# New addresses in SBUF for the buffers of a hybrid decoder layer: small vectors first, panels and w2 on multiples of 2048 bytes

## The chip, the cores and the metric

The kernel runs on the 8 cores of one Trainium2 chip. All cores run the same program on different rows, without talking to each other. The time is that of the slowest core, in microseconds (us) on the device. A profiled execution has a span for each core, from the first to the last instruction.

## The reference

The layer works on x of 1024 positions by 1024 features, in float32. Three sub-layers follow each other; each is modulated by shift, scale and gate vectors made from the conditioning vector c, and ends in a LayerNorm.

```
mods = silu(c) @ w_ada + b_ada                      # 9 vectors of 1024
u = h * (1 + sc1) + sh1
f = (silu(u @ w1) * (u @ w3)) @ w2                  # D_FF = 2816
h = LN(ALPHA * h + 0.5 * (1 + gt1) * f)
z = (h * (1 + sc2) + sh2) @ w_in + b_in             # q, k, v and pooling input, 1280 wide
y = concat(window attention with sinks, multi-scale pooling) @ w_out + b_out
h = LN(ALPHA * h + (1 + gt2) * y)
# third sub-layer: a second SwiGLU like the first, weights ffn2
```

## The kernel before

Each core owns one block of 128 positions (OWN) and also computes the block ahead of it (PREV) as far as attention and pooling need it. So ffn1 runs on two tiles of 128 rows, ffn2 on one.

Weights are streamed. The first two matrices of a feed-forward layer come as 11 **panels** of 128 partitions x 8 x 512 float32 (2 MB, 16384 bytes per partition), w2 as 11 blocks of 1 MB. Every product is made from three products of rounded halves: ScalarE writes the high half (`high`, `w_hi`, type fp32r), VectorE the low half (`low`, in place over `raw`; `w_lo`, in place over `w_raw`), and TensorE adds high x high, high x low and low x high. In a panel product (`panel_product`, lines L461 to L463) the panel is the streamed operand, 512 columns, and the activations `u_hi`, `u_lo` are the weights: 8 chunks x 3 = 24 matmuls. In `down` (L500 to L502) w2 is streamed: 2 column halves x 2 chunks x 3 = 12 matmuls of 512 columns in ffn1. ffn1 has 22 steps of one tile and one block; ffn2 has 11. Between them lie the input projection (panels ZA and ZB of 512 columns, ZC of 256), attention, pooling and the output projection.

All large loads are issued by SyncE (SP) in one order written out by hand, into 6 slots (`raw0` to `raw5`) for panels and for the matrix of the modulation vectors (`piece`, "ada", which VectorE multiplies and sums, L967), and 2 slots for w2. A load waits until its slot's earlier content has been used. The order of VectorE's work is also written out by hand, in a table of how many ada pieces go to which place.

Every SBUF buffer is placed by `at`, which hands out addresses one after another, rounded up to 32 bytes. The first address is 16512. Worked out from the sizes, in bytes per partition:

| buffer | before | modulo 256 | modulo 2048 | after | modulo 2048 |
|---|---|---|---|---|---|
| raw0, piece0, low0 (the next five 16384 apart) | 16512 | 128 | 128 | 18432 | 0 |
| high0, high1 | 114816, 131200 | 128 | 128 | 116736, 133120 | 0 |
| u_hi, u_lo | 147584, 155776 | 128 | 128 | 149504, 157696 | 0 |
| h, tmp, gate, c_row | from 163968 | 128 | 128 | from 165888 | 0 |
| gated | 184448 | 128 | 128 | 219136 | 0 |
| gt_hi0, gt_hi1, gt_lo0, gt_lo1 | from 186496 | 128 | 128, 1152 | from 221184 | 0, 1024 |
| tables | 190592 | 128 | 128 | 225280 | 0 |
| vec, mods, coef, keep, sinks, stats, small | from 192928 | mixed | mixed | from 16512 | mixed |
| w2_raw, w2_lo, w2_hi | from 194976 | 160 | 416 | from 186368 | 0 |
| z_own, q_t, k_t, window, w_pool (over w2) | from 194976 | 160 | 416 | from 186368 | 0 |
| z_prev, probs, pt, diff_t, b_in (over w2) | from 200096 | 160 | 1440 | from 191488 | 1024 |

Of the kernel before, what the change touches and what calls it, by code (L numbers as in the profile page):

```python
# [9 lines left out]
P = 128  # L10
D = 1024
S = 1024
KC = D // P
# [4 lines left out]
NH = 8  # L18
# [133 lines left out]
NV = 116  # L152

T_ID, T_OWN, T_OWN_T, T_PREV_T, T_ROPE, T_FLAG, T_NEG = 0, 128, 256, 384, 512, 576, 577
NT = 578
# [11 lines left out]
def layer(nc, t, o_out):  # L167
    f32, f32r, u32 = mybir.dt.float32, mybir.dt.float32r, mybir.dt.uint32
    ALU, ACT, AX = mybir.AluOpType, mybir.ActivationFunctionType, mybir.AxisListType
    cur = [(nc.sbuf_base + 31) // 32 * 32]  # L170

    def at(name, shape, dtype, offset=None):
        size = 4
        for x in shape[1:]:
            size *= x
        if offset is None:
            offset = cur[0]
            cur[0] += (size + 31) // 32 * 32
        return nc.alloc_sbuf_tensor_at(name, shape, dtype, offset=offset)


    raw_at = cur[0]
    raw = [at(f"raw{s}", [P, KC, H], f32) for s in range(RAW)]
    piece = [at(f"piece{s}", [P, GROUPS, D], f32, raw_at + s * KC * H * 4) for s in range(RAW)]
# [12 lines left out]
    c_one = tmp[0:1, :]  # L197

    g3_row, b3_row = (piece[SLOT[LAST_FREE]][0:1, i] for i in range(2))
    gated = at("gated", [P, 2, 2 * P], f32)  # L200

    gt_hi = [at(f"gt_hi{i}", [P, 2, P], f32r) for i in range(2)]
    gt_lo = [at(f"gt_lo{i}", [P, 2, P], f32r) for i in range(2)]
    tables = at("tables", [P, NT], f32)
    vec = at("vec", [P, NV], f32)
    ones = at("ones", [P, P], f32)
    mods = at("mods", [P, 9 * KC], f32)
    coef = at("coef", [P, 3, 2, KC], f32)
    keep = at("keep", [P, 2, 2, KC], f32)
    sinks = at("sinks", [P, 2 * NH], f32)  # L210
    stats = at("stats", [P, 18], f32)
    small = at("small", [P, 8 + 2 * 28 + KC], f32)
    warm = small[:, 5:6]
    mean_var, var_eps, half_pow, rstd = small[:, 0:2], small[:, 2:3], small[:, 3:4], small[:, 4:5]
    row_max, neg_max, sink_sh, sink_exp, row_sum, denom, recip = (
# [18 lines left out]
    w_pool = at("w_pool", [P, 4, P], f32)  # L234
    own_part = probs.rearrange("p t c n -> p (t c n)")
    cur[0] = max(cur[0], end)
    assert cur[0] <= nc.sbuf_usable_end, (cur[0], nc.sbuf_usable_end)
    ident = tables[:, T_ID:T_ID + P]
    z = (z_prev, z_own)
# [1117 lines left out]
```

## Time and profile before

| what | value |
|---|---|
| median of the 2 runs before | 419.98 us (419.25 to 420.71) |
| profiled execution, its own time | 419.41 us |
| span of its slowest core | 417.5 us (the cores: 412.7 to 417.5) |
| TensorE (PE) busy | 386.2 us, 93% |
| VectorE (DVE) busy | 322.8 us, 77% |
| ScalarE (ACT) busy | 201.6 us, 48% |
| moved by DMA | 120.06 MB, 288 GB/s over the span |

The engines run side by side, so their busy times do not add up to the span. The duration of a matmul in the records includes its way through the array, so that the durations of neighbours overlap; how fast TensorE goes is told by the distance between their starts. The granted clock (PEclk) is given as a share of 2.4 GHz.

### The profile page before, as it was taken

The numbers are of one execution on the slowest core, as the hardware profiler recorded it, in microseconds if no ns is written. First come the engines' busy times: TensorE is split into PE (matmuls) and PEld (weight loads), VectorE is DVE, ScalarE is ACT, GpSimd is POOL, SyncE is SP. The second block draws the span as 40 slices with busy tenths as digits, with TensorE's granted clock in tenths as the row PEclk, the third lists the DMA queues.
The fourth block names the chain that finished last, engine by engine and source line by source line (L and its number), as shares of the span: only waits on it lengthen the run. The fifth ranks groups of instructions, "written<-read, shape, count | busy, mean of one in ns | idle before, by whom it ended". The sixth has DMA issues, their size and how long they took to land.

```text
span 417.5 us, 4532 instructions; the slowest of 8 cores (412.7 to 417.5 us)
## 1 busy us (share of the span) xinstructions
PE 386.2 (93%) x1662; PEld 304.0 (73%) x1662; DVE 322.8 (77%) x507; ACT 201.6 (48%) x312; POOL 7.0 (2%) x16
## 2 busy tenths in 40 slices
PE   3438999999999999999999999899999999999994
PEld 1316578888888888888888887655688888888872
DVE  0549677766499969688999989956898899977846
ACT  2122546336254644336246380673596666666330
POOL 0000000000000000000000200000000000000000
PEclk9986999999999999999999999998788888888876
DMA  7999998999999999999999995899997999389301
GB/s 209 315 338 330 316 329 305 300 309 339 328 338 327 311 334 325 316 313 316 288 291 340 314 309 186 276 305 341 332 346 275 316 318 307 127 321 334 131 0 50
DMA packets 14119, 120.06 MB, mean 288 GB/s; under 512 B 1489, under 2 KB 2513, under 8 KB 6034
## 3 DMA queue, kind: packets, MB, share of 16 engines
q1 hardware_dynamic: 13634, 118.33, 86.0%
q0 software_dynamic: 464, 1.45, 1.3%
q8 instruction: 13, 0.21, 0.2%
q14 instruction: 8, 0.07, 0.1%
HBM read 119.25 MB, written 0.52 MB: 287 GB/s over the span
## 4 chain that ended last, share of the span: by engine, by line
PE 82%; DMA 10%; DVE 4%; SPq 2%; ACT 1%; issue 1%; POOL 0%; DVEq 0%; ACTq 0%
PE ps L461 16%; PE ps L463 16%; PE ps L462 16%; DMA raw<-up 10%; PE ps L500 8%; PE ps L502 8%; PE ps L501 8%; PE ps L637 4%; PE ps L487 2%; SPq L385 1%; PE ps L660 1%; PE ps L607 1%; DVE piece L967 1%; PE ps L514 1%; PE ps L717 1%
## 5 line engine op out<-in xcount | busy, mean ns | idle before, releaser
L461 PE MATMUL ps<-high,u_hi 128*128 128x512 f32 (+1 forms) x296 | 124.2, 420 | 9.1 <-DVE low L355 8.5
L355 DVE TENSOR_TENSOR low<-raw,high 128x1024 fp32r<-128x1024 f32 (+1 forms) x100 | 115.4, 1198 | 17.0 <-ACT high L740 16.8
L463 PE MATMUL ps<-high,u_lo 128*128 128x512 f32 (+1 forms) x296 | 120.3, 406 | 0.0
L462 PE MATMUL ps<-low,u_hi 128*128 128x512 f32 (+1 forms) x296 | 120.1, 406 | 0.0
L740 ACT ACTIVATE high<-raw 128x1024 fp32r<-128x1024 f32 (+1 forms) x100 | 97.5, 1035 | 5.2 <-DMA raw<-up 4.5
L967 DVE SCALAR_TENSOR_TENSOR piece<-piece,c_row 128x1024 f32<-128x1024 f32 x72 | 84.7, 1219 | 15.2 <-DMA piece<-ada 15.2
L461 PEld LDWEIGHTS ps<-high,u_hi 128*128 128x128 f32 x296 | 59.4, 201 | 23.3 <-DVE low L355 9.8
L463 PEld LDWEIGHTS ps<-high,u_lo 128*128 128x128 f32 x296 | 59.3, 200 | 12.6
L462 PEld LDWEIGHTS ps<-low,u_hi 128*128 128x128 f32 x296 | 59.4, 201 | 11.3 <-issue 0.2
L500 PE MATMUL ps<-w_hi,gt_hi 128*128 128x512 f32 (+1 forms) x154 | 58.7, 381 | 0.1
L502 PE MATMUL ps<-w_hi,gt_lo 128*128 128x512 f32 (+1 forms) x154 | 58.1, 378 | 0.0
L945 DVE TENSOR_TENSOR w_lo<-w_raw,w_hi 128x1024 fp32r<-128x1024 f32 x40 | 47.1, 1218 | 11.2 <-ACT w_hi L750 11.2
L501 PE MATMUL ps<-w_lo,gt_hi 128*128 128x512 f32 (+1 forms) x142 | 53.5, 377 | 0.0
L763 ACT ACTIVATE gt_hi<-ps 128x256 fp32r<-128x256 f32 x33 | 12.7, 385 | 84.2 <-PE ps L487 84.2
L750 ACT ACTIVATE w_hi<-w_raw 128x1024 fp32r<-128x1024 f32 x40 | 40.0, 1052 | 15.5 <-DMA w_raw<-down 15.5
L500 PEld LDWEIGHTS ps<-w_hi,gt_hi 128*128 128x128 f32 x154 | 31.5, 205 | 5.1 <-DVE gt_lo L954 0.3
L502 PEld LDWEIGHTS ps<-w_hi,gt_lo 128*128 128x128 f32 x154 | 31.5, 204 | 5.1
L501 PEld LDWEIGHTS ps<-w_lo,gt_hi 128*128 128x128 f32 x142 | 28.3, 200 | 4.6
L954 DVE TENSOR_TENSOR gt_lo<-ps,gt_hi 128x256 fp32r<-128x256 f32 x33 | 14.0, 423 | 20.9 <-ACT gt_hi L763 20.7
L756 ACT ACTIVATE gated<-ps 128x256 f32<-128x256 f32 x33 | 12.4, 382 | 28.4 <-PE ps L463 28.4
L820 ACT ACTIVATE tmp<-ps,coef 128x256 f32<-128x256 f32 x8 | 4.5, 564 | 31.2 <-DVE coef L976 20.7
L949 DVE TENSOR_TENSOR gated<-gated,ps 128x256 f32<-128x256 f32 x33 | 13.6, 416 | 6.0 <-ACT gated L756 5.9
(119 smaller groups left out, 259.8 us busy)
## 6 DMA issues: line engine op xcount, KB each, us to landing
raw<-up SPq DMA_DIRECT2D x22, 2048.0 KB, 15.5
piece<-ada SPq DMA_DIRECT2D x17, 2048.0 KB, 15.6
w_raw<-down SPq DMA_DIRECT2D x20, 1024.0 KB, 8.1
raw<-w_in SPq DMA_DIRECT2D x2, 2048.0 KB, 17.9
raw<-w_out SPq DMA_DIRECT2D x2, 2048.0 KB, 15.0
piece<-ada SPq DMA_DIRECT2D x4, 512.0 KB, 32.2
piece<-down SPq DMA_DIRECT2D x2, 1024.0 KB, 13.7
h<-x_rows SPq DMA_DIRECT2D x2, 512.0 KB, 12.2
```

The source lines that it names most:

```text
L355: eng.tensor_tensor(low[s][:, k, 0:n], raw[s][:, k, 0:n], high[w % HIGH][:, k, 0:n].bitcast(f32), ALU.subtract).then_inc(low_ok, 1)
L461: pe.matmul(out, x_h, high[hs][:, k, 0:n], start=(k == 0), stop=False)
L462: pe.matmul(out, x_h, low[ls][:, k, 0:n], start=False, stop=False)
L463: mm = pe.matmul(out, x_l, high[hs][:, k, 0:n], start=False, stop=(k == last))
L500: pe.matmul(out, gt_hi[e % 2][:, j], w2_hi[s][:, j, cols], start=(i == 0 and j == 0), stop=False)
L501: pe.matmul(out, gt_hi[e % 2][:, j], w2_lo_of(v)[:, j, cols], start=False, stop=False)
L502: mm = pe.matmul(out, gt_lo[e % 2][:, j], w2_hi[s][:, j, cols], start=False, stop=(last and j == 1))
L637: mm = pe.matmul(out, mixed[:, k], raw[SLOT[n]][:, k, cols.start - j * H:cols.stop - j * H], start=(first and k == ks[0]), stop=(last and ...
L740: act.activation(high[w % HIGH][:, k, 0:width_w], raw[SLOT[n]][:, k, 0:width_w], ACT.Copy).then_inc(high_ok, 1)
L750: act.activation(w2_hi[v % 2][:, j], w2_raw_of(v)[:, j], ACT.Copy).then_inc(w2h_ok, 1)
L945: dve.tensor_tensor(w2_lo_of(v)[:, j], w2_raw_of(v)[:, j], w2_hi[v % 2][:, j].bitcast(f32), ALU.subtract).then_inc(w2l_ok, 1)
L967: dve.scalar_tensor_tensor(row, row, 1.0, c_row[:, :], ALU.mult, ALU.mult, accum_out=out).then_inc(ada_sum, 1)
```

## The change

Only the order in which `at` is called changes, and one line rounds the running address up to a multiple of 2048 ahead of `raw`. The seven small buffers of vectors move to the front. `gated`, `gt_hi`, `gt_lo`, `tables` and `ones` move behind the area that w2 and the attention buffers share. With that, every buffer from `raw0` on starts at 0 or 1024 modulo 2048, `ones` excepted (227616, 288 modulo 2048). Sizes, slots, instructions, their order on each engine and their waits are the same.

```diff
+    vec = at("vec", [P, NV], f32)
+    mods = at("mods", [P, 9 * KC], f32)
+    coef = at("coef", [P, 3, 2, KC], f32)
+    keep = at("keep", [P, 2, 2, KC], f32)
+    sinks = at("sinks", [P, 2 * NH], f32)
+    stats = at("stats", [P, 18], f32)
+    small = at("small", [P, 8 + 2 * 28 + KC], f32)
+    cur[0] = (cur[0] + 2047) // 2048 * 2048
     raw_at = cur[0]
     raw = [at(f"raw{s}", [P, KC, H], f32) for s in range(RAW)]
...
     g3_row, b3_row = (piece[SLOT[LAST_FREE]][0:1, i] for i in range(2))
-    gated = at("gated", [P, 2, 2 * P], f32)
-
-    gt_hi = [at(f"gt_hi{i}", [P, 2, P], f32r) for i in range(2)]
-    gt_lo = [at(f"gt_lo{i}", [P, 2, P], f32r) for i in range(2)]
-    tables = at("tables", [P, NT], f32)
-    vec = at("vec", [P, NV], f32)
-    ones = at("ones", [P, P], f32)
-    mods = at("mods", [P, 9 * KC], f32)
-    coef = at("coef", [P, 3, 2, KC], f32)
-    keep = at("keep", [P, 2, 2, KC], f32)
-    sinks = at("sinks", [P, 2 * NH], f32)
-    stats = at("stats", [P, 18], f32)
-    small = at("small", [P, 8 + 2 * 28 + KC], f32)
...
     own_part = probs.rearrange("p t c n -> p (t c n)")
     cur[0] = max(cur[0], end)
+    gated = at("gated", [P, 2, 2 * P], f32)
+
+    gt_hi = [at(f"gt_hi{i}", [P, 2, P], f32r) for i in range(2)]
+    gt_lo = [at(f"gt_lo{i}", [P, 2, P], f32r) for i in range(2)]
+    tables = at("tables", [P, NT], f32)
+    ones = at("ones", [P, P], f32)
```

## Rows read from the trace of the kernel before

**Rows 1.** The page: busy time by engine, and the span in 40 slices.

```profile
PE 386.2 (93%) x1662; PEld 304.0 (73%) x1662; DVE 322.8 (77%) x507; ACT 201.6 (48%) x312; POOL 7.0 (2%) x16
...
PEclk9986999999999999999999999998788888888876
DMA  7999998999999999999999995899997999389301
GB/s 209 315 338 330 316 329 305 300 309 339 328 338 327 311 334 325 316 313 316 288 291 340 314 309 186 276 305 341 332 346 275 316 318 307 127 321 334 131 0 50
```

**Rows 2.** Stretches of core 3: busy time by engine, clock, DMA share, GB/s.

```profile
50.00:228.00 178.00, 177.77 (x800) 144.25 (x799) 141.96 (x210) 81.96 (x114) 0.56 (x1) 1.00 0.98 318
...
200.00:228.00 28.00, 28.00 (x129) 22.76 (x128) 26.44 (x46) 10.88 (x16) 0.56 (x1) 1.00 0.97 304
...
260.00:292.00 32.00, 29.86 (x121) 18.68 (x119) 23.01 (x49) 18.97 (x41) 0.12 (x1) 0.95 0.93 299
292.00:300.00 8.00, 6.80 (x24) 5.13 (x24) 6.96 (x17) 5.46 (x16) 0.43 (x1) 0.68 0.99 331
300.00:350.00 50.00, 50.00 (x228) 42.75 (x228) 42.86 (x47) 34.24 (x45) 0.00 (x0) 0.81 0.93 315
```

**Rows 3.** Groups by line and shape, VectorE and ScalarE: busy us, mean ns.

```profile
L355 DVE TENSOR_TENSOR low<-raw,high 128x1024 fp32r<-128x1024 f32 x96 | 112.9, 1219 | 17.0 <-ACT high L740 16.8
L740 ACT ACTIVATE high<-raw 128x1024 fp32r<-128x1024 f32 x96 | 95.4, 1053 | 5.2 <-DMA raw<-up 4.5 <-DMA raw<-w_in 0.7
...
L945 DVE TENSOR_TENSOR w_lo<-w_raw,w_hi 128x1024 fp32r<-128x1024 f32 x40 | 47.1, 1218 | 11.2 <-ACT w_hi L750 11.2
...
L355 DVE TENSOR_TENSOR low<-raw,high 128x512 fp32r<-128x512 f32 x4 | 2.5, 683 | 0.0
```

**Rows 4.** Timeline of TensorE, a panel product at full clock: start us, duration.

```profile
104.02 0.39 PE L462 MATMUL ps<-low,u_hi 128*128 128x512 f32 x1
...
106.74 0.39 PE L462 MATMUL ps<-low,u_hi 128*128 128x512 f32 x1
```

**Rows 5.** The same view, a w2 product at full clock.

```profile
110.16 0.40 PE L500 MATMUL ps<-w_hi,gt_hi 128*128 128x512 f32 x1
...
112.73 0.40 PE L502 MATMUL ps<-w_hi,gt_lo 128*128 128x512 f32 x1
```

**Rows 6.** The same view, a panel product of ffn2.

```profile
342.71 0.43 PE L462 MATMUL ps<-low,u_hi 128*128 128x512 f32 x1
...
345.34 0.43 PE L463 MATMUL ps<-high,u_lo 128*128 128x512 f32 x1
```

**Rows 7.** The same view, the product of the projection's panel ZC.

```profile
253.12 0.28 PE L461 MATMUL ps<-high,u_hi 128*128 128x256 f32 x1
...
255.52 0.28 PE L463 MATMUL ps<-high,u_lo 128*128 128x256 f32 x1
```

**Rows 8.** Timeline of ScalarE in ffn1: in brackets the idle time and its releaser.

```profile
127.60 1.06 ACT L750 ACTIVATE w_hi<-w_raw 128x1024 fp32r<-128x1024 f32 x1 [2.58 <-DMA w_raw<-down]
...
149.78 1.06 ACT L740 ACTIVATE high<-raw 128x1024 fp32r<-128x1024 f32 x1 [3.68 <-DMA raw<-up]
...
217.32 3.90 ACT L740 ACTIVATE high<-raw 128x1024 fp32r<-128x1024 f32 x4 [0.71 <-DMA raw<-w_in]
```

**Rows 9.** Timeline, TensorE and VectorE around panel 7.

```profile
145.08 0.40 PE L500 MATMUL ps<-w_hi,gt_hi 128*128 128x512 f32 x1
...
150.87 2.36 DVE L355 TENSOR_TENSOR low<-raw,high 128x1024 fp32r<-128x1024 f32 x2 [3.38 <-ACT high L740]
...
157.40 2.35 DVE L355 TENSOR_TENSOR low<-raw,high 128x1024 fp32r<-128x1024 f32 x2
...
159.28 0.48 PE L461 MATMUL ps<-high,u_hi 128*128 128x512 f32 x1
```

**Rows 10.** Spans and mean granted clock of two of the cores.

```profile
core 0: 412.7 us, clock 0.927
...
core 3: 417.5 us, clock 0.918
```

## The prediction

> **What bounds the kernel now.** I read the page's busy shares and slices first [rows 1]: TensorE is busy for 386.2 of 417.5 us, its clock is 0.9 or more in most slices and about 0.8 in the last twelve, and the DMA engines are at 0.9 or more in most slices up to the last ones. So two resources are close to their limits at once, and which of them holds the end has to be read by stage. Then the stretches [rows 2]: from 50 to 228 us (ffn1, 22 tile steps) TensorE is busy 177.77 of 178.00 us at clock 1.00 and the DMA engines 0.98 of the time at 318 GB/s; from 260 to 292 (mixing) both have gaps; from 300 on (ffn2) TensorE is busy all the time, at clock 0.81. TensorE sets the pace of both feed-forward stages, and in the first the transfers stand right behind it.
>
> The order of instructions is the same on every engine in both kernels: only addresses differ, so no term for added or moved work exists. The whole question is whether an address changes how long an access takes. For that I went through each kind of access.
>
> **VectorE and ScalarE: nothing.** The same operation on 1024 columns takes 1219 ns on panels (old offset 128 modulo 2048) and 1218 ns on w2 (old offset 416), and 683 ns on 512 columns, that is 536 ns for 512 more, 0.96 GHz at one element a cycle [rows 3]. ScalarE's split of a panel takes 1053 ns [rows 3] and lies beside TensorE's work as well. Two old residues, one price, and nothing per element to win. The small vectors appear only in instructions of that kind or shorter. Cost 0; I bound it at 3 ns per large operation, the spread of rows 3, times the 212 of VectorE = 0.6 us either way, all beside TensorE.
>
> **TensorE: here something shows.** I read the pace from start to start of back-to-back matmuls, not from the durations, since those overlap. Panels: 104.02 to 106.74 us, 12 steps, 0.2267 us each [rows 4]. w2: 110.16 to 112.73, 11 steps, 0.2336 us each [rows 5]. Both stream 512 columns of the same type with weights of the same size, at the same clock of 1.00; 512 columns at 2.4 GHz are 0.2133 us. In ffn2, at clock 0.81, the panels go from 342.71 to 345.34 in 10 steps, 0.263 us each [rows 6], and 0.263 x 0.81 = 0.213: no excess at all. The 256-column product of ZC takes 253.12 to 255.52 in 20 steps, 0.1200 us [rows 7], against 0.1067 for its columns. So at full clock each matmul pays an excess that does not grow with its length: 0.0134 us (32 columns, 128 bytes) for panels, the same for ZC, 0.0203 us (49 columns) for w2. It disappears when the clock is lower, as it would if something that feeds TensorE, and does not slow with the granted clock, takes that long.
>
> The old panels begin 128 bytes past a multiple of 256, w2 160 bytes past one. Suppose operands are read in pieces of 64 bytes, from the multiple of 256 below their start: panels 2176 bytes = 34 pieces = 544 columns = 0.2267 us; w2 2208 bytes = 35 pieces = 560 columns = 0.2333 us; ZC 1152 bytes = 18 pieces = 288 columns = 0.1200 us. All three paces come out. This is an inference from three numbers, with the two sizes chosen by me to fit, and a weaker reading fits as well: a fixed price of 32 columns for every such matmul, and 16 more for an operand that isn't on a multiple of 64. By the strong reading the new offsets (0 modulo 2048) free both excesses; by the weak one only w2's extra 0.0067 us.
>
> **The sum, strong reading.** Between 50 and 228 us lie 20 panel products of 24 matmuls (480) and 22 w2 products of 12 (264). 480 x 0.0134 = 6.4 us and 264 x 0.0203 = 5.4 us: 11.8 us of TensorE's time. The projection has 72 matmuls of 512 columns and 24 of 256: 96 x 0.0134 = 1.3 us. ffn2 gets nothing, since the clock there hides the excess (rows 6); if the old w2 excess still shows there by a ns or two, that is under 0.3 us.
>
> How much of the 11.8 us arrives? The transfers are the cover that is gone. They were busy for 0.98 of the stretch, so the same bytes can come at most 0.02 x 178 = 3.6 us sooner. ScalarE already stands waiting for them: 2.58 us for w2 block 5 at 127.60, 3.68 us for panel 7 at 149.78 and 0.71 us for the first projection panel at 217.32 [rows 8]. For w2 this costs nothing, as its product comes over 10 us later in the middle of the stage (block 5's begins at 145.08 [rows 9]). For panel 7 it does: VectorE starts on it at 150.87, works through its fixed order without a gap, and has the third part ready about 158.6 (half of the 2.35 us from 157.40) for a matmul that starts at 159.28 [rows 9]: 0.7 us of slack. So TensorE gains about 0.7 + 2 us by 150 us, then runs into the panel; after that loads are ahead until w2 10 and the projection panels, which again arrive just in time. At the end of the stage I take 3.6 + 0.7 = 4.3 us of the 11.8, and the late thing is a panel for ScalarE and VectorE, who are themselves busy 26.44 of 28 us from 200 to 228 (VectorE, rows 2). Of the projection's 1.3 us I take 1.0, less 0.7 for waits that now fall between engines that were covered: 4.6 us. The profiled execution took 419.41 us, 1.9 more than its span of 417.5, and 0.57 less than the median of 419.98. 419.41 - 4.6 = 414.8; at the median's level 415.4 us.
>
> **Transfers.** A row of a panel is 16384 bytes per partition and now starts on a multiple of 2048. No row shows two alignments of a transfer with all else equal. I bound the effect from below by 0 and from above by the same 128 bytes in 16384 that TensorE would pay, or twice that if both ends count: 0.8 to 1.6% of 178 us, 1.4 to 2.8 us. I take 0, nearer to rows 2, where the engines hold 318 GB/s over the whole stretch and 331 from 292 to 300 us on the old addresses. The Trainium skill (DMA: Bandwidth & Descriptors, How a descriptor splits into AXI transactions) says that a transfer which does not start on 256 bytes fetches from the boundary below and spends beats on unused bytes; by it a panel row would go from 65 transactions to 64, and the sum would be 2.8 us larger. No run here shows it yet.
>
> **Rivals.**
> Nothing changes: 420.0 us. The excess is fixed for this kind of matmul, and w2's extra comes from the short runs on one bank of its product (6 matmuls, against 12 and more). Against it: w2's pace of rows 5 holds over both banks, and 49 columns is close to 48. For it: the fixed part needs no address at all. The Trainium skill (SBUF - State Buffer, SBUF: two separate sides, the note on cachelines) gives lines of 16 bytes; all old offsets are multiples of 32, so by that rule no operand gains a line and this rival's time is the result.
>
> Weak reading: 264 x 0.0067 = 1.8 us, nearly all within the slack of rows 8 and 9: 1.6 us, 418.4 us. For it: 32 columns are also a round number in an array of 128 rows.
>
> The transfers gain too (or were less of a limit than their share says): then 2.8 us more of the 11.8 arrive, 412.6 us; with all 11.8 + 1.3 us, 406.9 us. For it: slices of 338 to 341 GB/s in the same stretch [rows 1], over the mean of 318. Against it: those are single slices at the same busy share.
>
> Slower: a TensorE that does more per microsecond loses its full clock earlier. Now it falls inside the stretch 260:292 (0.95), then 0.81 for all that is left. If it fell earlier, each matmul of 512 columns would take 0.263 instead of 0.213 to 0.227 us; at 4.4 matmuls a microsecond that is 0.16 to 0.22 us lost per microsecond. To turn 4.6 us of gain into a loss the fall must move forward by more than 25 us, to before the end of the projection, and to lose over 2% it must come 70 us earlier. For it: cores with the lower mean clock have the longer spans (0.918 with 417.5, 0.927 with 412.7) [rows 10]. Against it: the full clock held through 178 us of unbroken work. 421 to 424 us.
>
> **How the numbers follow.** Strong reading with the transfers as its limit 0.40 (411.8 to 417.5), weak reading 0.22 (417.5 to 419.5), nothing 0.22 (419.5 to 420.8), transfers gain too 0.11 (407 to 411.6), clock earlier 0.05. The likeliest gives 415.4 us. The range 411.0 to 420.8 leaves out most of the two last. 2%, about what a measurement here can tell from no change, is 8.4 us: faster than 411.6 is the fourth case, 0.11; slower than 428.4 only a part of the last, 0.03; the rest, 0.86, is within.
>
> **What would show it.** Strong reading: start-to-start paces of 0.213 to 0.216 us for panels and w2 at clock 1.00, unchanged 0.263 at 0.81; TensorE no longer busy all of 50 to 228, with idle time ended by low or high parts; more of ScalarE's idle time ended by DMA; the same GB/s. Weak: both paces 0.2267. Nothing: 0.2267 and 0.2336. VectorE at 1219 ns in every case. I am wrong in my largest step if the paces drop and TensorE still never waits: then the DMA share was no limit. And I am wrong if a pace rises, as when operands that now all start on one residue meet in one part of the memory; the panels, their low and high halves already shared a residue, and only w2 and the gated tiles join them.

## The result, and the profile after

The changed kernel took 418.0 us (median of 12 runs, 416.35 to 436.49) against 419.43 us (11 runs) for the kernel before on the same chip: a ratio of 0.9956, 95% interval 0.9937 to 0.9975. By the ratio it is faster by 1.9 us (1.0 to 2.6), not by the 4.6 forecast. In some executions the cores of a die run at a lower granted clock and take longer (436.49 us is one), and the ratio and interval here and below leave these out; the plain medians lie 1.4 us apart. The profiled execution took 417.21 us, its slowest core 415.3. In it cores 4 and 5 kept their full clock from 300 to 350 us (1.00, where every core had 0.81 before), so I compare core 3, which had the longest span before and runs at the same clock in both traces.

Core 3's span and clock answer to [rows 10]:

```profile
core 3: 414.7 us, clock 0.925
```

The page after, answering to [rows 1]: busy time, and the slices of clock and transfers.

```profile
PE 381.5 (92%) x1662; PEld 302.7 (73%) x1662; DVE 322.8 (78%) x507; ACT 201.3 (48%) x312; POOL 7.0 (2%) x16
...
PEclk9977999999999999999999999998788888888876
DMA  7999999989999999989899984999998989299301
```

VectorE's records sum to exactly as much as before. TensorE's sum to 4.7 us less, but this page is of another core (1, before 3), so I take nothing from that. The stretches of core 3 answer to [rows 2]; the columns are the same. They are: stretch, its length, busy time and number of instructions of TensorE, its weight loads, VectorE, ScalarE and GpSimd, then TensorE's granted clock, the DMA engines' busy share and GB/s.

```profile
50.00:228.00 178.00, 177.46 (x807) 145.53 (x808) 143.15 (x212) 83.48 (x118) 0.56 (x1) 1.00 0.98 323
200.00:228.00 28.00, 27.94 (x132) 22.94 (x131) 26.72 (x47) 11.50 (x18) 0.56 (x1) 1.00 0.96 308
...
260.00:292.00 32.00, 29.00 (x120) 18.19 (x119) 22.97 (x49) 18.90 (x42) 0.55 (x1) 0.95 0.98 315
...
300.00:350.00 50.00, 50.00 (x229) 42.87 (x228) 44.08 (x50) 36.50 (x46) 0.00 (x0) 0.81 0.97 315
```

In the same 178 us TensorE starts 807 matmuls instead of 800. The transfers are as full as before (0.98). Now the paces, core 3 again. A panel product at full clock, answering to [rows 4]:

```profile
104.16 0.39 PE L463 MATMUL ps<-low,u_hi 128*128 128x512 f32 x1
...
106.88 0.39 PE L463 MATMUL ps<-low,u_hi 128*128 128x512 f32 x1
```

12 steps in 2.72 us: 0.2267, unchanged to the last digit. A w2 product, answering to [rows 5]:

```profile
110.31 0.39 PE L501 MATMUL ps<-w_hi,gt_hi 128*128 128x512 f32 x1
...
112.80 0.39 PE L503 MATMUL ps<-w_hi,gt_lo 128*128 128x512 f32 x1
```

11 steps in 2.49 us: 0.2264 instead of 0.2336. This is the main thing that the change did.

It did a second, smaller one to the panels that follow a w2 product. Timeline of core 3, the first and the eighth matmul of panel products that begin right behind w2, first before, then after:

```profile
150.69 0.40 PE L461 MATMUL ps<-high,u_hi 128*128 128x512 f32 x1
...
152.31 0.39 PE L462 MATMUL ps<-low,u_hi 128*128 128x512 f32 x1
```

```profile
150.34 0.39 PE L462 MATMUL ps<-high,u_hi 128*128 128x512 f32 x1
...
151.93 0.39 PE L463 MATMUL ps<-low,u_hi 128*128 128x512 f32 x1
```

7 steps of 0.2314 us before and 0.2271 after. Before, the first seven or so steps of such a product were slow and uneven, and then it settled at 0.2267; now it runs at that from its start. Over all cores the mean step of the panel products between 50 and 228 us went from 0.2288 to 0.2280 us, an estimated 0.4 us for 480 matmuls.

The panels of ffn2 (against [rows 6]) and the product of ZC (against [rows 7]) are as they were:

```profile
339.40 0.43 PE L462 MATMUL ps<-high,u_hi 128*128 128x512 f32 x1
...
342.29 0.43 PE L464 MATMUL ps<-high,u_lo 128*128 128x512 f32 x1
...
251.80 0.28 PE L462 MATMUL ps<-high,u_hi 128*128 128x256 f32 x1
...
254.19 0.28 PE L464 MATMUL ps<-high,u_lo 128*128 128x256 f32 x1
```

That is 11 steps of 0.263 us and 20 of 0.1195. ScalarE's waits for transfers, answering to [rows 8]:

```profile
128.11 2.01 ACT L751 ACTIVATE w_hi<-w_raw 128x1024 fp32r<-128x1024 f32 x2 [3.15 <-DMA w_raw<-down]
...
149.78 2.01 ACT L741 ACTIVATE high<-raw 128x1024 fp32r<-128x1024 f32 x2 [3.35 <-DMA raw<-up]
...
216.19 3.90 ACT L741 ACTIVATE high<-raw 128x1024 fp32r<-128x1024 f32 x4 [0.66 <-DMA raw<-w_in]
```

Panel 7 is split at 149.78 us in both traces, although TensorE had gained on w2 by then; the first projection panel comes 1.1 us sooner. Three groups by line and shape (core 1) answer to [rows 3]: means of 1220 and 1219 ns for VectorE and 1053 for ScalarE, against 1219, 1218 and 1053.

```profile
L356 DVE TENSOR_TENSOR low<-raw,high 128x1024 fp32r<-128x1024 f32 x96 | 113.0, 1220 | 16.4 <-ACT high L741 16.3
...
L741 ACT ACTIVATE high<-raw 128x1024 fp32r<-128x1024 f32 x96 | 95.3, 1053 | 4.4 <-DMA raw<-up 4.0 <-DMA raw<-w_in 0.3
...
L946 DVE TENSOR_TENSOR w_lo<-w_raw,w_hi 128x1024 fp32r<-128x1024 f32 x40 | 47.1, 1219 | 11.2 <-ACT w_hi L751 11.2
```

### The profile page after: what moved, and what is told of

It reads as the page before. It is cut to its first block, busy times and chain, and to the rows that moved or that the text cites. A ratio compares the mean times of both kernels' runs of the same rounds, so it can differ in the third digit from the quotient of the medians.

```text
span 415.3 us, 4532 instructions; the slowest of 8 cores (398.5 to 415.3 us)
## 1 busy us (share of the span) xinstructions
PE 381.5 (92%) x1662; PEld 302.7 (73%) x1662; DVE 322.8 (78%) x507; ACT 201.3 (48%) x312; POOL 7.0 (2%) x16
## 4 chain that ended last, share of the span: by engine, by line
PE 80%; DVE 10%; DMA 5%; ACT 2%; issue 1%; SPq 1%; POOL 0%; DVEq 0%; ACTq 0%
PE ps L462 16%; PE ps L464 16%; PE ps L463 16%; PE ps L501 8%; PE ps L502 7%; PE ps L503 7%; DMA piece<-ada 5%; DVE piece L968 4%; PE ps L638 4%; PE ps L488 2%; DVE low L356 1%; PE ps L661 1%; DVE stats L1053 1%; PE ps L718 1%; PE ps L515 1%
## 5 line engine op out<-in xcount | busy, mean ns | idle before, releaser
L462 PE MATMUL ps<-high,u_hi 128*128 128x512 f32 (+1 forms) x296 | 123.1, 416 | 11.8 <-DVE low L356 10.1
L968 DVE SCALAR_TENSOR_TENSOR piece<-piece,c_row 128x1024 f32<-128x1024 f32 x72 | 84.7, 1220 | 16.1 <-DMA piece<-ada 16.1
L946 DVE TENSOR_TENSOR w_lo<-w_raw,w_hi 128x1024 fp32r<-128x1024 f32 x40 | 47.1, 1219 | 11.2 <-ACT w_hi L751 11.2
```

What stands on the lines that cost most here:

```text
L462: pe.matmul(out, x_h, high[hs][:, k, 0:n], start=(k == 0), stop=False)
L946: dve.tensor_tensor(w2_lo_of(v)[:, j], w2_raw_of(v)[:, j], w2_hi[v % 2][:, j].bitcast(f32), ALU.subtract).then_inc(w2l_ok, 1)
L968: dve.scalar_tensor_tensor(row, row, 1.0, c_row[:, :], ALU.mult, ALU.mult, accum_out=out).then_inc(ada_sum, 1)
```

## The experiments

The runs were made on four other chips: e1, e2, e3 and m1 on one, m2, m3 and e4 on the second, e5, e6, e7 and m4 on the third, e8, e9 and m5 on the fourth. On all four TensorE keeps the full clock (or nearly) through ffn2 (1.00 from 300 to 350 us in e1), so that the kernel before takes 407.7 to 407.9 us there. Each time is given as a share of that of the kernel before on the same chip. Lines of kernel.py shift by a few with each edit.

**Three placements.** Which alignment counts, and of which operand? w2 alone on a multiple of 64 (e1):

```diff
+    cur[0] = (cur[0] + 63) // 64 * 64
     over = cur[0]
```

> The kernel before with one edit: the area of w2 (and of the attention buffers that share it) starts 32 bytes later, at 448 modulo 2048, a multiple of 64 and not of 256. Panels, activations, gated tiles and tables keep their old addresses. Theory (64 bytes): what costs is a streamed operand that does not start on a multiple of 64 bytes, wherever else it lies; w2's pace falls from 0.2336 to 0.227 us and 264 matmuls give 1.8 us: 0.9955 to 0.9960 of before, the whole gain of the change. Rival (neighbourhood): the gain comes from the new places as a whole, 2048 alignment or the gated tiles and tables behind w2; then this edit gives nothing, 1.000, and w2 stays at 0.2336. Rival (strong reading of the prediction, 256 bytes): w2 at 192 modulo 256 would cost 560 columns as before, 1.000.

Measured: 0.9964 (0.9927 to 1.0000), which by itself would fit the theory and leaves room for the rivals. Timeline of TensorE, core 0, the first and the last matmul of the two w2 products in a row (24 matmuls, 23 steps):

```profile
109.29 0.40 PE L501 MATMUL ps<-w_hi,gt_hi 128*128 128x512 f32 x1
...
114.57 0.39 PE L503 MATMUL ps<-w_hi,gt_lo 128*128 128x512 f32 x1
```

0.2296 us a step. Neither 0.227 nor 0.2336: w2 now starts on a multiple of 64 and still pays about two fifths of its old excess over the panels' pace. By its pace the theory of 64 bytes fails here, and so does each rival.

Panels on 2048, w2 not (e2):

```diff
+    cur[0] += 32
     over = cur[0]
...
-    cur[0] = max(cur[0], end)
+    cur[0] = (max(cur[0], end) + 63) // 64 * 64
```

> The changed kernel with the area of w2 32 bytes later (32 modulo 2048) and the gated tiles and tables on multiples of 64 behind it; panels and activations stay at 0 modulo 2048. Theory (64 bytes): w2's pace goes back to 0.2336 us, panels stay at 0.227, and the time is that of the kernel before, 0.999 to 1.001. Rival (neighbourhood, 2048 for panels): the gain of 0.4% stays, 0.9956.

Measured: 0.9993 (0.9954 to 1.0032). From the seventh step of a product on, w2's mean pace over the eight cores was 0.2332 us and that of the panels 0.2280 (0.2276 in the kernel before). Moving the panels to multiples of 2048 does nothing for their pace.

Panels 32 bytes off (e3):

```diff
-    cur[0] = (cur[0] + 2047) // 2048 * 2048
+    cur[0] = (cur[0] + 2047) // 2048 * 2048 + 32
...
+    cur[0] += 32
     mixed = at("mixed", [P, KC, P], f32, cur[0])
```

> The changed kernel with raw, low and high 32 bytes past a multiple of 64, everything else on multiples of 64. Theory (64 bytes): panels at full clock go from 0.227 to 0.2335 us; 528 + 72 matmuls of 512 columns and 24 of 256 in ffn1 and the projection, some 600 of them at full clock with TensorE busy: 4.0 us more than the changed kernel, 2.1 more than before, 1.005 of before; in ffn2, at clock 0.81, both stay at 0.263 and nothing is added. Rival (only w2 is sensitive, for the short runs of its product): 0.9956, as the changed kernel.

Measured: 1.0004 (0.9973 to 1.0036), less than the 1.005 expected. But the panels' pace did change, 12 steps in 2.80 us, 0.2333:

```profile
118.75 0.40 PE L463 MATMUL ps<-high,u_hi 128*128 128x512 f32 x1
...
121.55 0.40 PE L463 MATMUL ps<-high,u_hi 128*128 128x512 f32 x1
```

So panels can have the excess of 16 columns too; in the kernel before they merely did not.

**Paces by themselves.** A kernel that only streams matmuls:

```python
for n in range(N):
    pe.matmul(out, weights[:, n % 3 * P:(n % 3 + 1) * P], moving[:, offset:offset + 512], start=True, stop=True)
```

> Not the layer: a kernel that only streams matmuls back to back, 200 to warm up and then 36 of each of 17 forms, with idle neighbours; the output is a product of two rows of x and no result of the layer. Streamed operand fp32r, 512 columns, at 0, 32, 64, 16, 128 and 160 bytes past a multiple of 2048; 480 columns at 32; 256 columns at 0 and 32; 512 columns with weights at 32, with the same weights every time, with 64 weight columns, with two banks in turn; bfloat16 512 columns at 0 and 32; float32 256 columns at 0 and 32. Theory (64 bytes plus a fixed price): 0.2267 at 0, 64 and 128, 0.2333 at 16, 32 and 160; 0.1200 and 0.1267 for 256 columns; whatever the weights' place. Rival for the fixed 32 columns: they are the switch of weights, then the same weights (or 64 weight columns) give less than 0.2267. If they belong to fp32r, bfloat16 shows 0.213 to 0.216 and no difference between 0 and 32 bytes. If they come from the other engines' traffic in the layer, all fp32r forms here show 0.2133 to 0.216.

The mean start-to-start times of all cores, in us (offsets in bytes):

| form | mean | form | mean |
|---|---|---|---|
| fp32r 512 at 0 | 0.2267 | same weights every time | 0.2270 |
| at 32 | 0.2333 | 64 weight columns | 0.2300 |
| at 64 | 0.2288 | two banks in turn | 0.2267 |
| at 128 | 0.2326 | **weights at 32, stream at 0** | 0.2333 |
| 256 columns at 0 | 0.1200 | bfloat16 at 0 | 0.2158 |
| 256 columns at 32 | 0.1167 | float32 256 columns (a record of two passes) | 0.2158 |

Three things fall out. The 32 columns that panels pay are there with idle neighbours and at offset 0, so the old offset was not their cause: the prediction's main term is gone. They belong to fp32r: bfloat16 pays 6 columns (0.2158 against 0.2133), and so does a record of float32. And 32 bytes of shift on the weights alone cost as much as on the stream, which no rule about the streamed operand can give.

That made a new theory: the load of the next matmul's weights runs under the stream, and what counts is how far the two addresses lie apart (below, distance: the stream's address less that of the weights, modulo 256).

> Not the layer: 150 matmuls to warm up, then 20 of each form, back to back with idle neighbours (the output is no result of the layer). All stream 512 columns of fp32r; the weights start on a multiple of 2048 (chunks 512 bytes apart, in turn), the streamed operand at 29 offsets from 0 to 2048 bytes. Theory A (alignment of the streamed operand to 64 bytes): 0.2267 on every multiple of 64, 0.2333 elsewhere. Theory B (the first paces kernel speaks for it: 32 bytes of shift of the weights alone cost as much as 32 bytes of the streamed operand): the streamed read and the weight load that runs under it meet in the memory, and the pace depends on the distance of the two addresses. Then multiples of 64 differ among themselves, 0.2288 at 64 and 0.2326 at 128 come back, the pattern repeats with some period, and some distance may be faster than 0.2267, down to 0.2158, the pace of bfloat16.

| stream's offset, weights at 0 | mean us | offset | mean us |
|---|---|---|---|
| 0 | 0.2267 | 256 | 0.2273 |
| 32 | 0.2333 | 512 | 0.2286 |
| 64 | 0.2287 | 768 | 0.2267 |
| 128 | 0.2333 | 1024, 1280, 1536, 1792, 2048 | 0.2267 |
| 192 | 0.2333 | 384, 640, 896 | 0.2321, 0.2333, 0.2334 |

The pattern repeats with 256 bytes, and only a distance of 0 is cheap. The 0.2273 at 256 and 0.2286 at 512 come from the first 5 to 10 steps behind another form, which are uneven (0.224 to 0.236); the last eight steps give 0.2267 at every multiple of 256. At 64 they stay at about 0.229. The same in rows of the trace: timeline of core 0, in which matmuls of one kind are merged (start, time from the first start to the last end, count); a step is (time - 0.39) / (count - 1). They are the offsets 0, 32, 64, 128 and 192.

```profile
54.07 4.24 PE L215 MATMUL ps<-mov,wts 128*128 128x512 f32 x18
...
72.57 4.13 PE L215 MATMUL ps<-mov,wts 128*128 128x512 f32 x17
...
91.19 4.06 PE L215 MATMUL ps<-mov,wts 128*128 128x512 f32 x17
...
109.68 4.13 PE L215 MATMUL ps<-mov,wts 128*128 128x512 f32 x17
...
119.04 4.13 PE L215 MATMUL ps<-mov,wts 128*128 128x512 f32 x17
```

0.2265, 0.2338, 0.2294, 0.2338 and 0.2338 us.

> The same kind of kernel with pairs: both operands shifted by the same 16 to 256 bytes, the weights alone shifted by 16 to 1024, and mixed pairs (the output is no result of the layer). Theory A (alignment of the streamed operand): 0.2267 whenever the streamed operand is on a multiple of 64, so for all shifts of the weights alone, and 0.2333 for both at 16, 32, 96 or 160. Theory B (distance): 0.2267 whenever both are shifted alike, 0.2333 for a distance of 32 either way, and the pairs 128/160 and 192/128, which are those of the kernel before and of the kernel with w2 at 448 modulo 2048, give 0.2333 and about 0.229.

Both shifted alike by 32, 64, 96, 128, 160 or 192: a mean of 0.2280 us each (16: 0.2300). Weights alone by 32, 64, 192, 256, 512: 0.2333, 0.2333, 0.2287, 0.2267, 0.2267. The pair of the kernel before, w2 at 160 and weights at 128: 0.2333. The pair of the first placement, 192 and 128: 0.2287. Core 0, both at 32, then the weights alone at 32:

```profile
62.20 4.28 PE L215 MATMUL ps<-mov,wts 128*128 128x512 f32 x18
...
98.73 4.36 PE L215 MATMUL ps<-mov,wts 128*128 128x512 f32 x18
```

0.2288 against 0.2335 us. The 2 ns over 0.2267 are again the start of the form. The same view in narrower windows: both at 32, the first and then the last steps, and the last steps with the weights alone at 32:

```profile
61.97 2.70 PE L215 MATMUL ps<-mov,wts 128*128 128x512 f32 x11
...
64.28 2.20 PE L215 MATMUL ps<-mov,wts 128*128 128x512 f32 x9
...
100.60 2.26 PE L215 MATMUL ps<-mov,wts 128*128 128x512 f32 x9
```

0.2310, then 0.2263, against 0.2338 us. In the last eight steps all pairs shifted alike by 32 to 256 bytes stand at 0.2267; both at 16 stay at 0.2303, the one exception. So the distance theory holds for shifts of 32 bytes and more, and a new pair of addresses needs up to ten matmuls to reach its pace. The panels behind a w2 product did the same in the layer. Why it is so stays open.

**The theory in the layer.** First, distance 0 with nothing on a multiple of 256, the kernel before with one line more (e5):

```diff
+    cur[0] += 224
     over = cur[0]
```

> The kernel before with one edit: the area of w2 starts 224 bytes later, at 640 modulo 2048, which is 128 modulo 256 as the gated tiles (its weights) and all else. Nothing is at a multiple of 256 or 2048. Theory (distance): what counts is how far the streamed operand lies from the weights modulo 256; here 0, so w2's pace is 0.2267 us as in the changed kernel and the time is 0.9955 to 0.996 of before. Rival (alignment to 256 or 2048 of the streamed operand): 128 past a multiple of 256 is worse than the 192 of the first experiment, pace 0.230 or more, time 0.998 to 1.000.

Then the changed kernel with only the weights of w2's product moved (e6):

```diff
+    cur[0] += 32
     gt_hi = [at(f"gt_hi{i}", [P, 2, P], f32r) for i in range(2)]
     gt_lo = [at(f"gt_lo{i}", [P, 2, P], f32r) for i in range(2)]
+    cur[0] += 32
     tables = at("tables", [P, NT], f32)
```

> The changed kernel with only the tiles gt_hi and gt_lo, the weights of the w2 product, 32 bytes later (tables on a multiple of 64 behind them); every panel and w2 buffer stays at 0 modulo 2048. Theory (distance): w2's pace goes back to about 0.2333 us and the gain is lost, 0.999 to 1.001 of before. Rival (alignment of the streamed operand, whichever the step): all streamed operands are still on 2048, so the pace stays 0.227 and the time 0.9956.

And the changed kernel with everything moved alike (e7):

```diff
-    cur[0] = (cur[0] + 2047) // 2048 * 2048
+    cur[0] = (cur[0] + 2047) // 2048 * 2048 + 32
```

> The changed kernel with everything from raw on 32 bytes later: no large buffer starts on a multiple of 64, all distances are as in the changed kernel. Theory (distance): paces 0.227 for panels and w2 and 0.9956 of before, as the changed kernel. Rival (alignment): panels and w2 at 0.2333, 600 and 264 matmuls at full clock, 1.004 of before or more.

Timelines of core 0, first and last matmul of two w2 products (23 steps), first of the 224 bytes, then of the moved weights, then of all moved:

```profile
109.03 0.39 PE L501 MATMUL ps<-w_hi,gt_hi 128*128 128x512 f32 x1
...
114.25 0.39 PE L503 MATMUL ps<-w_hi,gt_lo 128*128 128x512 f32 x1
```

```profile
111.17 0.39 PE L503 MATMUL ps<-w_hi,gt_hi 128*128 128x512 f32 x1
...
116.53 0.40 PE L505 MATMUL ps<-w_hi,gt_lo 128*128 128x512 f32 x1
```

```profile
107.86 0.39 PE L501 MATMUL ps<-w_hi,gt_hi 128*128 128x512 f32 x1
...
113.07 0.39 PE L503 MATMUL ps<-w_hi,gt_lo 128*128 128x512 f32 x1
```

0.2270, 0.2330 and 0.2265 us. The paces decide all three for the distance: w2 128 bytes past 256 is as good as on 2048, w2 on 2048 with its weights 32 bytes off is as bad as before, and a kernel without one large buffer on a multiple of 64 is as good as the changed one. The times are less clear: 0.9993 (0.9961 to 1.0024), 0.9972 (0.9946 to 0.9997) and 0.9958 (0.9922 to 0.9995). The first came out slower than its expectation of 0.9955 to 0.996 and the second faster than its 0.999 to 1.001; only the third met it. By the slowest core these three cannot be ordered.

**Does TensorE's time reach the end?** Two matmuls of 24 left out of each ffn1 panel product of the kernel before (e4):

```diff
-                    pe.matmul(out, x_h, low[ls][:, k, 0:n], start=False, stop=False)
+                    if w >= BLOCKS or k < KC - 2:
+                        pe.matmul(out, x_h, low[ls][:, k, 0:n], start=False, stop=False)
```

> The kernel before without 2 of the 24 matmuls of each ffn1 panel product (the product with the low half for the last two chunks is left out, so the result is less exact; loads, splits and waits stay). It asks what happens to time taken off TensorE in ffn1, the step of the prediction after the excess: 44 matmuls, 10.0 us of TensorE, 9.1 of them where the transfers are full. Prediction's step (transfers are the limit right behind): 4 to 5.5 us arrive, 0.987 to 0.990 of before. Rival (transfers follow, the DMA share was no limit): 9 to 10 us, 0.976 to 0.978.

Measured: 0.9896 (0.9875 to 0.9917), from three executions: 4.2 us of the 10.0. Its stretch of ffn1 on core 3, in the columns of [rows 2]:

```profile
50.00:228.00 178.00, 174.04 (x776) 139.65 (x777) 145.18 (x222) 86.98 (x125) 0.87 (x2) 1.00 1.00 329
```

TensorE now stands idle for 4.0 us of it (2.2 to 6.8 over the eight cores; 0.2 on core 3 in [rows 2]), with the DMA engines busy 0.98 to 1.00 of the time. So the transfers take back a large part of what does not arrive, as the prediction had it. How the rest divides over the later stages was not taken apart.

The changed kernel itself on the fourth of these chips (e9):

> The changed kernel as it is, on the chip of the experiments, whose TensorE keeps its full clock also in ffn2. If TensorE's gain in the w2 products of ffn1 (1.8 us) passes to the end as on the first chip: 0.995 to 0.997 of before. In ffn2 the 256-column products of w2 are at 0.1200 us at distance 0 against 0.1167 to 0.118 at distance 32 (a slight loss, 0.2 to 0.4 us), those of 512 columns gain 0.0067 each (66 of them, 0.4 us): nothing in sum.

Measured: 0.9991 (0.9959 to 1.0022). That is above the 0.995 to 0.997 expected, and neither a gain of that size nor no gain is excluded: by the slowest core the change is not resolved on this chip.

Both excesses at once, the third placement's edit and 32 bytes more ahead of the gated tiles (e8):

```diff
+    cur[0] += 32
     gated = at("gated", [P, 2, 2 * P], f32)
```

> The changed kernel with panels 32 bytes before the residue of their weights, and w2 32 bytes before that of its own: both excesses of 16 columns at once. TensorE pays for 600 panel matmuls and 264 w2 matmuls 0.0067 us each, 5.8 us more than the changed kernel in ffn1 and the projection, and on this chip for 264 more panel matmuls in ffn2 (1.8 us). Theory (distance, and the transfers give part of it back as they took part of the gain in the run with fewer matmuls): 3 to 5 us over the changed kernel, 1.003 to 1.008 of before. If the pace of TensorE did not matter for the end at all: 0.996 to 1.000.

Measured: 1.0048 (1.0020 to 1.0076), as expected, and the only placement whose interval lies wholly on the slow side of 1.

The slowest of eight cores is a noisy number, since it takes whichever core was late. Each execution lists the span of every core. Their mean over the cores scatters by only 0.5 to 0.9 us from one execution to the next, and the table has its average in us, over the executions that the ratios use (8 to 12 of each changed placement, three of e4, 6 to 27 of the kernel before on each chip):

| kernel | TensorE's time against before, ffn1 and projection | mean span |
|---|---|---|
| before | 0 | 402.8 to 402.9 |
| e8, panels and w2 off | +3.9 | 404.9 |
| e3, panels off, w2 at distance 0 | +3.9 - 1.8 | 403.7 |
| e2, w2 off as before | 0 | 402.4 |
| e6, w2's weights off | 0 | 402.1 |
| e1, w2 at distance 64 | -1.0 | 402.1 |
| e5, w2 at distance 0 | -1.8 | 401.6 |
| e7, all moved alike | -1.8 | 401.4 |
| changed (e9) | -1.8 | 401.2 |
| e4, 44 matmuls fewer | -10.0 | 398.2 |

The middle column is 600 panel matmuls and 264 of w2 by the measured difference of 0.0065 to 0.0067 us (0.0037 for e1); ffn2, where panels that are off cost an estimated 1.8 us more on these chips (e8, e3), is not in it. The order is that of TensorE's time. Each mean is uncertain by 0.2 to 0.4 us, so the safest comparisons are those on one chip. In the old places, w2 at distance 0 is 1.2 us better than before (e5). In the new places it is 0.7 us better with its weights at distance 0 than with them off (e7 against e6), and 3.7 us lie between both excesses and none (e8 against e9). The new places with w2 off are 0.5 and 0.7 us better than before (e2, e6), which the distance does not explain; but with w2 at distance 0 the new places are only 0.2 us better than the old (e7 against e5). Whether the new places give anything of their own stays open, below 1 us.

**What the 32 columns are.**

> Not the layer: 150 matmuls to warm up, then 20 of each form (the output is no result of the layer). Weights 4 to 28 bytes ahead of the streamed operand, streams of 128, 256, 384 and 480 columns at several distances, and bfloat16. The 32 columns that are left at distance 0 are open. If the excess comes once for each weight load, it is 0.0133 us at every length: 0.1200 for 256 columns, 0.1733 for 384, 0.2133 for 480. If it comes with the stream, it shrinks with the length. If the two reads of 4-byte elements meet, bfloat16 with half the bytes shows 0.2158 at any distance. A distance with less than 0.2267 for 512 columns would point to a faster kernel.

Distance 0: 0.1200, 0.1733 and 0.2267 us for 256, 384 and 512 columns, 0.0133 over the columns each time, which looks like a price for each matmul and not for each column. But 480 columns take 0.2167, 0.0167 over, and 128 take 0.1116, 0.058 over, so it is not one fixed price either. bfloat16 takes 0.2158 at 0 and 32 bytes. The cost of a distance is one of 512 columns: 384 columns take 0.1733 at 32 bytes as at 0, and 256 take 0.1167 to 0.1202 at every distance, least at 32, so that for them distance 0 is not the best. Weights 4 to 28 bytes ahead gave 0.2307 to 0.2350 with 512 columns; nothing was below 0.2267.

> Not the layer: 150 matmuls to warm up, then 24 of each form (the output is no result of the layer). The question is what the 32 columns are that remain at distance 0. Theory (two reads meet): the stream of one matmul and the load of the next one's weights, both 4 bytes an element, share the way out of the memory; then fp32r and bfloat16 in turn, where each fp32r stream runs beside a bfloat16 load and the other way round, need less than the mean of 0.2267 and 0.2158, near 0.2158 each, and the distance does not matter there; 64 rows or 32 weight columns change little or help. Rival (fixed price of an fp32r matmul as such): in turn they need the mean, 0.2212. Also: the stream in two or four pieces 2048 or 1024 bytes apart, and the pair of distance 16 once after distance 0 and once after a pair of distance 0 shifted by 256, because it gave 0.2267 in one run and 0.2334 in another.

In turn, a pair of fp32r and bfloat16 took 0.460 us, that is 0.230 each: more than either alone. The change of type has a cost of its own and hides what was asked, so this is inconclusive. 64 rows took 0.2290, 32 weight columns 0.2317, two or four pieces 0.2267. The odd pair (stream at 0, weights at 16) took 0.2331 to the end of its form after a form with a distance, and 0.2267 from its first step after one without; no run shows why. What the 32 columns are stays open. What is shown is that none of the addresses tried takes a matmul of 512 columns below them.

## Why the prediction was wrong, point by point

The direction was right, the size wrong: 4.6 us forecast, 1.9 measured, less than half of it.

**The step that failed is the strong reading.** It took the panels' 32 columns (0.0134 us) for bytes read ahead of a misplaced start, because 128 bytes past a multiple of 256 gave just that number. 480 panel matmuls, two thirds of w2's excess and the projection's 96 hung on it, over 11 of the 13.1 us of TensorE's time. The panels' pace after is 0.2267 us, and the idle-neighbour kernel shows it at offset 0. Three paces were fitted with two sizes that I was free to choose; the fit was no evidence. What the runs showed in its place: an excess of 32 columns that none of the addresses tried removes, and 16 more, 0.0067 us a matmul, where the streamed operand and its weights do not lie on the same residue modulo 256 (less at a distance of 64). In the kernel before that was w2 alone, so 1.8 us of TensorE's time stood where I had put 11.8 for ffn1.

**The weak reading had the right size on the wrong ground.** It gave w2's extra 0.0067 us x 264 = 1.8 us, and 418.4 us; the pace fell by 0.0072 (core 3) and the time by 1.9 us. But it said that a stream must start on a multiple of 64. e1 does that and keeps about two fifths of the excess; e6 does that and keeps all of it; e7 does not and has none. That its number came out is luck as far as its rule goes. In the kernel before, w2 lay 160 past a multiple of 256 and its weights 128; panels and their weights lay both at 128. The change moved w2 onto the residue of its weights, and that is the gain as far as the runs can assign it.

**The step on the transfers held.** I let 4.3 us of 11.8 arrive; e4 took off 10.0 and 4.2 arrived, and panel 7 came at 149.78 us in both traces. For the gain at hand, 1.8 us on w2 and an estimated 0.4 us on the panels behind it, the limit mattered little: by the mean spans 1.2 to 1.7 us arrived on the other chips (e5, e7, e9), and the 4.3 us that I thought the transfers would let through were more than the gain.

**VectorE and ScalarE at nothing**: held. VectorE's records sum to 322.8 us before and after, and the means by shape differ by 1 ns at most.

**Transfers themselves at nothing**: 318 and 323 GB/s in the same stretch on core 3, at a share of 0.98 both times. The Trainium skill (DMA: Bandwidth & Descriptors, How a descriptor splits into AXI transactions) would have a row go from 65 transactions to 64, an estimated 1.6% less, or 12 ns of a packet of 16384 bytes. 323 against 318 is 1.6% as well, but TensorE asked for the bytes sooner. The packets themselves say more. Between 50 and 228 us, over all cores, one of 16384 bytes took on average 789.9 ns with the panels 128 bytes past a multiple of 256 (e1) and 789.2 with them on it (e2), on one chip; on another chip 787.4 with the panels 128 past (e5), 788.8 on it (e6) and 788.7 with them 32 past (e7). On the first chip it went from 787.5 before to 777.3 after, which these two pairs do not repeat. So these traces do not bear out the gain that the rule would give.

**The nothing rival** rested on lines of 16 bytes (the Trainium skill, SBUF — State Buffer, SBUF: two separate sides): by them no old offset could matter. A shift of 32 bytes costs 0.0067 us, so the measurement decides against that reading for fp32r at full clock. Its other ground, that w2's extra comes from the short runs of its product, falls too: the product is the same in e5 and takes 0.2270 us a step. **The clock** fell at nearly the same place in both traces (in 260 to 292 us 0.95 on core 3 before and after, on core 2 0.95 and 0.90); the slower rival did not occur.

## What to carry to other kernels

When TensorE streams fp32r at its full clock, place a streamed buffer and the buffer of its weights on the same residue modulo 256: 32 bytes between them cost 3% of each matmul of 512 columns here (0.2333 against 0.2267 us), and the absolute residue does not matter as long as both are on multiples of 32 bytes. This was seen with 512 columns: 384 showed no difference, and 256 were a little cheaper off distance 0. Read a pace from its tenth step on, since the first ones behind another pair of buffers are uneven. Read the pace from start to start and compare products with each other: two products of the same form with different paces, as in [rows 4] and [rows 5], are the sign. And a constant excess that a placement rule reproduces exactly should be looked for at another placement, or with idle neighbours, before the rest of the sum is hung on it.

## What the runs showed of the hardware that was not expected

- An fp32r matmul costs 0.0133 us beyond its columns for 256, 384 and 512 columns at full clock and distance 0, with idle neighbours and either with one bank or with two in turn (m1, m4); 480 columns cost 0.0167 and 128 cost 0.058. With 64 weight columns 512 take 0.2300 us, with 32 0.2317. bfloat16 costs 0.0025 us. At clock 0.81 the excess of fp32r is gone (0.263 us for 512 columns).
- With 512 columns of fp32r the pace depends on stream and weights together, with a period of 256 bytes: 0.2267 at distance 0, 0.2287 to 0.229 at 64, 0.2333 at 32, 128 and 192. With 384 columns it does not.
- It also depends on what ran before. Behind another pair of addresses the first steps, up to ten, are uneven (0.224 to 0.236 us), and then the pace settles. The pair of stream at 0 and weights at 16 stayed at 0.2267 or at 0.2333, by what was ahead of it.
- fp32r and bfloat16 in turn cost 0.230 us a matmul, more than either alone (0.2267, 0.2158).
- A packet of 16384 bytes took as long on a multiple of 256 as 128 bytes past it (789.2 and 789.9 ns in e2 and e1, 788.8 and 787.4 in e6 and e5; on the first chip 777.3 and 787.5).
